# Mixing two heads of a state-space block together on alternate column halves of the matmul array

## The chip, the core and the metric

The kernel runs on one core of a Trainium2 chip, in one launch. The metric is device microseconds of one execution; the kernel before has a median of 2592.53 us over 3 runs (2590.75 to 2593.39). All of the arithmetic around the change is fp32.

## What is computed

The reference is a chain of two models over 256 tokens of width 1024: one block with a two-branch mixer (a convolution branch and a state-space branch with 32 heads) and a mixture of 64 experts, then two layers with attention, gated linear attention, another state-space mixer and a feed-forward net. The change lies in the state-space branch of the first block, whose core is:

```python
a_cs = jnp.cumsum(ad, axis=2)
...
seg = a_cs[:, :, :, None] - a_cs[:, :, None, :]
lmat = jnp.exp(jnp.where(causal, seg, -jnp.inf))
cb = jnp.einsum('bclgn,bcsgn->bclsg', cc, bc)
y_diag = jnp.einsum('bclsgr,bcsgrp->bclgrp', cb[..., None] * lmat, x)
...
y = y + d_skip.astype(f32)[:, None] * xh
y = y.reshape(bsz, seq, D_INNER).astype(n.dtype) * jax.nn.silu(z)
...
y = _rmsnorm(y.reshape(bsz, seq, SSM_GROUPS, gs), ssm_norm_g.reshape(SSM_GROUPS, gs))
```

Here `x` is the head's input times dt. There are 32 heads of 64 channels in 4 groups of 8. The reference goes by chunks of 64 tokens with a carried state; the kernel computes the same sums as a causal product over 128-token blocks: y of a head is its 64 columns of x times dt, against a weight matrix of tokens by tokens (decay times the group's cb).

## The kernel before, in words

Every engine runs its own instruction stream, in order, with semaphores between them. TensorE's stream for the first block is `mixer_pe`, VectorE's `mixer_ve`, ScalarE's `mixer_ac`, SyncE's `mixer_sp`; each has the same loop `for h in range(34)`, one step per head and two to drain.

In step h, in this order, TensorE issues: `decay(h)` (L431: the row of cumulated decays of head h, spread over 128 partitions by a 32-row product into a PSUM bank); a `filler` in three steps of four (eight products at L176 for the z and gate projections, which are independent of the heads); in every fourth step `ada_columns` (L342, eight records of one column, which read what ScalarE copied at L530) ; at h = 5, 13, 21 `prepare` of the next group (cb at L417 and L418, transposes of x at L171); `mix(h - 2)` (L443 and L444); in every fourth step `ada_rows` (L333: four strips of 32 columns in turn, twice, each 512 wide); at h = 10, 18, 26 the rest of a group's square sum (L201).

`mix(h)` waits until head h is weighed, then multiplies its x times dt (stationary, 128x64) by two pieces of its weight matrix, 256 and 128 columns wide. An even head writes partitions 0 to 63 of a bank, the odd head after it partitions 64 to 127 of the same bank. After the odd head the bank is read by VectorE, and for the upper two pairs of a group a square sum follows.

VectorE's step h: `decay(h)` (L753 to L755: three parts of the exponent of head h into one of four buffers `lb`, once head h-4 has been mixed), `weigh(h-1)` (L759), a few taps of the 31-tap convolution (L700), in some steps the ada sum (L676) and `prepare` (L737 to L745), and after an odd head y (L765, reads the bank) and y times silu(z) (L768); after a group its norm (L218, L777). ScalarE takes the exponent (L583, with a table load), evicts the filler (L568, L570), squares (L194), copies the ada rows (L530) and takes the root (L208).

The weights of fillers and ada rows come by DMA into four slots; SyncE issues a load when the slot's last user is done. PSUM has seven banks in rotation: `Ring.take` picks the bank that was taken longest ago and isn't open, and waits for its last reader. After the loop come the last fillers, the output projections (L488 to L490), the router, and the experts, whose 384 loads of 1 MB are issued by SyncE at L942.

Of the kernel before, what the change touches and what calls it, by code (L numbers as in the profile page):

```python
# [16 lines left out]
T = 256  # L17
# [162 lines left out]
def w_tile(w, k0, k1, c0, c1):  # L180
# [4 lines left out]
SQ = {"n1": 0, "y": 8, "ln": 24, "h": 32, "moe": 40, "in0": 48, "cq0": 56, "ckv0": 59, "mid0": 61, "in1": 69, "cq1": 77, "ckv1": 80,  # L185
      "mid1": 82}
ROOT = {"n1": 0, "y": 1, "ln": 5, "h": 6, "moe": 7, "in0": 8, "cq0": 9, "ckv0": 10, "mid0": 11, "in1": 12, "cq1": 13, "ckv1": 14, "mid1": 15}
# [9 lines left out]
def square_sum(k, e, g, r, first, last):  # L197
    e.wait_ge(*k.at("square", g + 1))
    if first and r:
        e.wait_ge(*k.at("root", r))  # L200
    e.matmul(k.pb[SUMS][:, 0:T], k.con("ones"), k.tiles(85 + g % 2, 1)[:, 0, :], start=first, stop=last).then_inc(k.s("squared_sum"), 1)  # L201
# [25 lines left out]
def fills_at(h):  # L227
    return h % 4 != 3
# [36 lines left out]
def mixer_slot(k, e, what, i, shape):  # L265

    n = LOADS.index((what, i))
    e.wait_ge(*k.at(f"slot{n % 4}", 16 * (n // 4 + 1)))
    return k.slot(n % 4, shape)
# [57 lines left out]
def ada_rows(k, e, ring, blk):  # L327
    w = mixer_slot(k, e, "ada", blk, [128, 8, 512])
    b = ring.take(("ada", blk))
    for i in range(2):  # L330
        for j in range(4):
            kt = 2 * j + i
            ins = e.matmul(k.pb[b][32 * j:32 * j + 32, :], k.sc[:, kt:kt + 1].to_broadcast([128, 32]), w[:, kt, :], start=(i == 0), stop=(i == 1))  # L333
    ins.then_inc(k.s("ada_rows"), 1)
    ring.until(b, *k.at("ada_row", blk + 1))


def ada_columns(k, e, ring, blk):
    b = ring.take(("mod", blk))
    e.wait_ge(*k.at("ada_row", blk + 1))  # L340
    for i in range(4):
        ins = e.matmul(k.pb[b][:, i:i + 1], k.scratch(17, 512)[:, 128 * i:128 * i + 128], k.con("first"), start=True, stop=True)  # L342
    ins.then_inc(k.s("ada_columns"), 1)
    ring.until(b, *k.at("mod", blk + 1))


def mixer_pe(k, e, emptied):
    m_ = Mix(k)
    n1, uc, xa, z = m_.n1, m_.uc, m_.xa, m_.z
    ring = Ring(e, [0, 1, 2, 3, 4, 5, 6], k.bank, emptied)  # L350
# [11 lines left out]
    def product(name, w, c0, cols=128):  # L362
        b = ring.take(name)
        return b, k.group(e, k.pb[b][0:cols, 0:T], [(w[:, i, c0:c0 + cols], rhs[i]) for i in range(8)])

    e.wait_ge(*k.at("n1", 8))
    for blk in range(2):
        w = mixer_slot(k, e, "b", blk, [128, 8, 512])
        for i in range(4):
            b, ins = product(("b", 4 * blk + i), w, 128 * i)  # L370
# [3 lines left out]
        for i in range(4):  # L374
            b, ins = product(("a", 4 * blk + i), w, 128 * i)
            ins.then_inc(k.s("mm_a"), 1)
            ring.until(b, *k.at("ut", 4 * blk + i + 1))
    for blk in range(6):
        w = mixer_slot(k, e, "x", blk, [128, 8, 512])
        for i in range(4):  # L380
            b, ins = product(("x", 4 * blk + i), w, 128 * i)
            ins.then_inc(k.s("mm_x"), 1)
            ring.until(b, *k.at("xt", 4 * blk + i + 1))
    b, ins = product(("dt", 0), mixer_slot(k, e, "dt", 0, [128, 8, 32]), 0, 32)
    ins.then_inc(k.s("mm_dt"), 1)
    ring.until(b, *k.at("dt", 1))
    fills = [0]
    sums = []

    def filler():  # L390
        n = fills[0]
        if n == 32:
            return
        fills[0] += 1
        if n % 4 == 0:
            w = mixer_slot(k, e, "f", n // 4, [128, 8, 512])
        else:
            w = k.slot(LOADS.index(("f", n // 4)) % 4, [128, 8, 512])
        b, ins = product(("f", n), w, 128 * (n % 4))
        ins.then_inc(k.s("mm_f"), 1)  # L400
        ring.until(b, *k.at("zg", n + 1))
# [3 lines left out]
    b = ring.take(("col", 0))  # L405
    e.wait_ge(*k.at("rest", 1))
    for i, x in enumerate((m_.dt[:, 0:128], m_.dt[:, 128:256], m_.cs[:, 0:128], m_.cs[:, 128:256], m_.rest)):
        ins = k.turn(e, k.pb[b][:, 32 * i:32 * i + 32], x, 32)
# [3 lines left out]
    def prepare(grp):  # L412
        bm, cm = xa[:, 16 + grp, :], xa[:, 20 + grp, :]
        b = ring.take(("cb", grp))
        p = k.pb[b]
        e.wait_ge(*k.at("xa", 24))
        e.matmul(p[:, 0:256], bm[:, 0:128], cm, start=True, stop=True)  # L417
        e.matmul(p[:, 256:384], bm[:, 128:256], cm[:, 128:256], start=True, stop=True).then_inc(k.s("cb"), 1)  # L418
        ring.until(b, *k.at("gt", grp + 1))
        for tt in range(2):  # L420
            b = ring.take(("xdt", 2 * grp + tt))
            for m in range(4):
                ins = k.turn(e, k.pb[b][:, 128 * m:128 * m + 128], xa[:, 4 * grp + m, 128 * tt:128 * tt + 128])
            ins.then_inc(k.s("x_turned"), 1)
            ring.until(b, *k.at("xdt", 2 * grp + tt + 1))

    def decay(h):
        b = ring.take(("cs", h))
        if h == 0:
            e.wait_ge(*k.at("col", 1))  # L430
        e.matmul(k.pb[b][:, 0:T], k.con("ident")[0:32, h:h + 1].to_broadcast([32, 128]), m_.cs, start=True, stop=True).then_inc(k.s("cs_row"), 1)  # L431
        ring.until(b, *k.at("decay", h + 1))

    def mix(h):
        grp, hh = h // 8, h % 8
        lbuf, xd = m_.lb[h % 4], m_.xdt[grp % 2]
        if hh % 2 == 0:
            sums.append(ring.take(("y", h // 2)))
        yp = k.pb[sums[-1]]
        o = 64 * (hh % 2)  # L440
        e.wait_ge(*k.at("weighed", h + 1))
        e.wait_ge(*k.at("xdt", 2 * grp + 2))
        e.matmul(yp[o:o + 64, 0:T], xd[:, 0, hh, :], lbuf[:, 0:256], start=True, stop=False)  # L443
        e.matmul(yp[o:o + 64, 128:T], xd[:, 1, hh, :], lbuf[:, 256:384], start=False, stop=True).then_inc(k.s("mixed"), 1)  # L444
        if hh % 2 == 1:
            ring.until(sums[-1], *k.at("y", h // 2 + 1))
            if hh >= 5:
                i = hh // 2 - 2
                square_sum(k, e, SQ["y"] + 4 * grp + i, ROOT["y"] + grp, i == 0, False)

    def rest_of_sum(grp):
        for i in (2, 3):
            square_sum(k, e, SQ["y"] + 4 * grp + i, ROOT["y"] + grp, False, i == 3)

    prepare(0)
    for h in range(34):
        if h < 32:
            decay(h)
        if fills_at(h):
            filler()  # L460
        if h % 4 == 1 and h < 32:
            ada_columns(k, e, ring, 4 + h // 4)
        if h % 8 == 5 and h < 24:
            prepare(h // 8 + 1)
        if h >= 2:
            mix(h - 2)
        if h % 4 == 0 and h < 32:
            ada_rows(k, e, ring, 4 + h // 4)
        if h >= 10 and h % 8 == 2:
            rest_of_sum(h // 8 - 1)  # L470
# [3 lines left out]
    b = ring.take(("mean", 0))  # L474
# [6 lines left out]
    def halved_product(n, w, c0, x, kt, late):  # L481

        b = ring.take(("tail", n))
        (wl, wh), (xl, xh) = w, x
        for j in range(kt):
            if late:
                e.wait_ge(*k.at(late, 8 * j // kt + 1))
            e.matmul(k.pb[b][:, 0:T], wh[:, j, c0:c0 + 128], xh[:, j, :], start=(j == 0), stop=False)  # L488
            e.matmul(k.pb[b][:, 0:T], wl[:, j, c0:c0 + 128], xh[:, j, :], start=False, stop=False)  # L489
            ins = e.matmul(k.pb[b][:, 0:T], wh[:, j, c0:c0 + 128], xl[:, j, :], start=False, stop=(j == kt - 1))  # L490
        ins.then_inc(k.s("mm_tail"), 1)
        return b

    for j in range(8):
# [7 lines left out]
        for i in range(cols):  # L502
            n = (TAIL_GROUPS[j - 1] if j else 0) + i
            b = halved_product(n, w, 128 * i, x, kt, late)
# [1927 lines left out]
def build(nc, a, out):  # L2432
    with ExitStack() as ctx:
        k = Kernel(nc, ctx, a, out)
        with nc.Block() as block:
# [10 lines left out]
            @block.tensor  # L2446
            def _(e):
                emptied_by = {}
                mixer_pe(k, e, emptied_by)
                moe_pe(k, e, emptied_by)  # L2450
                layer_pe(k, e, 0, emptied_by)
                layer_pe(k, e, 1, emptied_by)
# [98 lines left out]
```

## Time and profile before

| | |
|---|---|
| median of 3 runs | 2592.53 us (2590.75 to 2593.39) |
| span of the profiled execution | 2593.9 us |
| PE (TensorE) busy | 2171.7 us, 84% |
| DVE (VectorE) busy | 1030.7 us, 40% |
| ACT (ScalarE) busy | 677.7 us, 26% |
| DMA | 631.45 MB, mean 243 GB/s |
| the loop over heads | from 193.65 us (first L431) to 371.38 us (end of the last L444) |

In the rows below PE is TensorE's matmuls, PEld its weight loads, SPq SyncE's queue. An fp32 product appears as two records, each a pass over all of its columns. A record's duration goes from its start to the end of its drain, so records in a row overlap, and what one costs is read from start to start. "A <- B" says that A's engine stood idle until B released it; "issue" says that the profile shows no releaser. Times are microseconds from the start of the span.

### The profile page before, as it was taken

Reading aid. Unit: us, or ns where it says so; the run is one execution under the profiler, and the core shown is the slowest. Engines: PE = TensorE matmul, PEld = TensorE weight load, DVE = VectorE, ACT = ScalarE, POOL = GpSimd, SP = SyncE. Lnnn points to the kernel's source line nnn. Section 1 sums busy time; section 2 is a strip of 40 time slices with the busy share of each in tenths; the row PEclk is TensorE's granted clock in tenths of the full one; section 3 lists DMA queues with packets and bytes.
Section 4 is the critical chain, followed back from the end, with each engine's and each line's share of the span. In section 5 each row is a group of like instructions: output and inputs, shape, how many; then the busy total and the mean of one; then the engine's idle time right before and its main releaser. Section 6 shows DMA issues by size and latency. Waiting matters only on the chain.

```text
span 2593.9 us, 31929 instructions
## 1 busy us (share of the span) xinstructions
PE 2171.7 (84%) x13027; PEld 1588.3 (61%) x13027; DVE 1030.7 (40%) x2121; ACT 677.7 (26%) x1054; POOL 28.1 (1%) x47
## 2 busy tenths in 40 slices
PE   7999999876666666666667689979999999889999
PEld 4886679833322333233333266758899867668999
DVE  1577865510010010001010146772565257753653
ACT  2125665300000000000000122631554224623542
POOL 0000000000000000000000200000000200000000
PEclk8999999888888887888888899989999999999999
DMA  8443544599999999999999823214345424223442
GB/s 326 146 149 130 187 166 159 207 380 421 421 385 422 421 421 421 421 421 421 421 421 419 322 61 139 107 40 157 135 174 185 135 82 147 98 98 130 162 179 99
DMA packets 174501, 631.45 MB, mean 243 GB/s; under 512 B 10816, under 2 KB 28768, under 8 KB 125200
## 3 DMA queue, kind: packets, MB, share of 16 engines
q1 hardware_dynamic: 173008, 628.07, 61.8%
q0 software_dynamic: 1344, 1.28, 0.3%
q8 instruction: 106, 1.74, 0.3%
q14 instruction: 43, 0.35, 0.0%
HBM read 628.28 MB, written 1.05 MB: 243 GB/s over the span
## 4 chain that ended last, share of the span: by engine, by line
PE 57%; DMA 27%; DVE 10%; ACT 3%; SPq 2%; issue 1%; DVEq 0%; ACTq 0%
DMA ring<-in_w 26%; PE pb L176 23%; PE pb L1771 5%; PE pb L1772 5%; PE pb L1773 5%; PE pb L1055 4%; PE pb L1029 4%; SPq L942 2%; PE pb L1721 1%; PE pb L490 1%; PE pb L489 1%; PE pb L488 1%; DVE ar L2290 1%; PE pb L201 1%; DMA ring<-in_w_ada 1%
## 5 line engine op out<-in xcount | busy, mean ns | idle before, releaser
L176 PE MATMUL pb<-ar,ring 128*128 128x256 f32 (+1 forms) x2896 | 670.5, 391 | 49.8 <-ACT ar L1927 16.0
L176 PEld LDWEIGHTS pb<-ar,ring 128*128 128x128 f32 (+1 forms) x2896 | 554.8, 194 | 155.6 <-issue 54.7
L1029 PE MATMUL pb<-ring,ar 128*32 128x512 f32 x2048 | 277.0, 696 | 124.7 <-DMA ring<-in_w 124.1
L1771 PE MATMUL pb<-act,parts 128*128 128x256 f32 x1152 | 331.7, 288 | 12.1 <-DVE act L2375 12.1
L1772 PE MATMUL pb<-act,parts 128*128 128x256 f32 x1152 | 328.1, 285 | 0.0
L1773 PE MATMUL pb<-act,parts 128*128 128x256 f32 x1152 | 328.1, 285 | 0.0
L1055 PE MATMUL pb<-ring,ar 128*32 128x512 f32 x1024 | 172.1, 833 | 124.3 <-DMA ring<-in_w 124.3
L1029 PEld LDWEIGHTS pb<-ring,ar 128*32 128x32 f32 x2048 | 75.2, 125 | 306.0 <-issue 305.3
L1771 PEld LDWEIGHTS pb<-act,parts 128*128 128x128 f32 x1152 | 223.4, 194 | 13.3 <-issue 12.9
L1772 PEld LDWEIGHTS pb<-act,parts 128*128 128x128 f32 x1152 | 223.4, 194 | 0.4
L1773 PEld LDWEIGHTS pb<-act,parts 128*128 128x128 f32 x1152 | 223.2, 194 | 0.0
L1849 DVE TENSOR_TENSOR parts<-ring,parts 128x2048 fp32r<-128x2048 f32 x72 | 161.8, 2288 | 111.3 <-ACT parts L1842 111.3
L1055 PEld LDWEIGHTS pb<-ring,ar 128*32 128x32 f32 x1024 | 46.8, 146 | 237.5 <-issue 235.6
L1252 DVE TENSOR_TENSOR ar<-ar,pb 128x512 f32<-128x512 f32 x16 | 11.0, 688 | 425.4 <-PE pb L1029 425.4
L1106 ACT ACTIVATE ar<-pb 128x512 f32<-128x512 f32 x16 | 9.6, 597 | 599.6 <-PE pb L1055 599.6
L176 PE MATMUL pb<-ar 128*128 128x128 f32 x512 | 126.5, 421 | 44.7 <-DVE ar L1229 42.5
L176 PEld LDWEIGHTS pb<-ar 128*128 128x128 f32 x512 | 123.4, 335 | 59.0 <-DVE ar L1229 56.7
L1842 ACT ACTIVATE parts<-ring 128x2048 fp32r<-128x2048 f32 x72 | 133.5, 1901 | 79.0 <-PE pb L1773 76.3
L1260 DVE COPY ar<-pb 128x512 f32<-128x512 f32 x16 | 11.1, 692 | 285.7 <-PE pb L1055 285.7
L700 DVE SCALAR_TENSOR_TENSOR ar<-ar,par 128x256 f32<-128x256 f32 x240 | 104.7, 478 | 0.0
L1100 ACT ACTIVATE ar<-pb 128x512 f32<-128x512 f32 x16 | 9.6, 598 | 319.2 <-PE pb L1029 319.2
L488 PE MATMUL pb<-act,parts 128*128 128x256 f32 x256 | 73.7, 288 | 0.0
(367 smaller groups left out, 2416.3 us busy)
## 6 DMA issues: line engine op xcount, KB each, us to landing
ring<-in_w SPq DMA_DIRECT2D x384, 1024.0 KB, 18.7
ring<-in_w_in SPq DMA_DIRECT2D x36, 2048.0 KB, 7.8
ring<-in_w_ff SPq DMA_DIRECT2D x32, 2048.0 KB, 8.7
ring<-in_w_ada SPq DMA_DIRECT2D x12, 2048.0 KB, 12.1
ring<-in_w_ssm_out SPq DMA_DIRECT2D x4, 2048.0 KB, 8.2
ring<-in_w_out SPq DMA_DIRECT2D x4, 2048.0 KB, 7.9
ring<-in_w_cv_out SPq DMA_DIRECT2D x2, 2048.0 KB, 8.3
ring<-in_w_mix_out SPq DMA_DIRECT2D x2, 2048.0 KB, 7.7
```

The lines of the kernel that those rows point to most:

```text
L176: ins = e.matmul(out, l, r, start=(i == 0), stop=(i == len(pairs) - 1))
L201: e.matmul(k.pb[SUMS][:, 0:T], k.con("ones"), k.tiles(85 + g % 2, 1)[:, 0, :], start=first, stop=last).then_inc(k.s("squared_sum"), 1)
L488: e.matmul(k.pb[b][:, 0:T], wh[:, j, c0:c0 + 128], xh[:, j, :], start=(j == 0), stop=False)
L700: made[m] = o.done(e.scalar_tensor_tensor(uc[:, m, :], ut[:, m, j:j + T], cw[:, m, j:j + 1], uc[:, m, :], ALU.mult, ALU.add), k.s("taps") ...
L942: e.dma_start(half_slot(k, n, [128, kt, 2048 // kt]), src).then_inc(k.s(f"expert{n % HALVES}"), 16)
L1029: ins = e.matmul(k.pb[b][32 * j:32 * j + 32, :], v.xg[i][:, kt, 32 * j:32 * j + 32], w[j][:, m, :], start=(kt == 0), stop=(kt == 7))
L1055: ins = e.matmul(k.pb[yb[c]][32 * j:32 * j + 32, :], v.ht[i][:, kt, 32 * j:32 * j + 32], w[j][:, m, 512 * c:512 * c + 512], start=(kt == 0 ...
L1771: e.matmul(k.pb[b][:, 0:T], wh[:, kt, c0:c0 + 128], xh, start=(first and kt == 0), stop=False)
L1772: e.matmul(k.pb[b][:, 0:T], wl[:, kt, c0:c0 + 128], xh, start=False, stop=False)
L1773: ins = e.matmul(k.pb[b][:, 0:T], wh[:, kt, c0:c0 + 128], xl, start=False, stop=(last and kt == 7))
L1842: o.done(o.e.activation(high[:, 4 * i:4 * i + 4, :], raw[:, 4 * i:4 * i + 4, :], ACT.Copy), k.s("ff_high"))
L1849: o.done(o.e.tensor_tensor(low[:, 4 * i:4 * i + 4, :], raw[:, 4 * i:4 * i + 4, :], high[:, 4 * i:4 * i + 4, :].bitcast(F32), ALU.subtract) ...
```

## The change

`mix(h)` becomes `mix_pair(h)`, which runs in odd steps alone, for heads h-3 and h-2 together. It takes the bank then, waits for the odd head's weighing (and with it for the even head's), and issues the four products in the order: first piece of the even head, first piece of the odd head, second piece of the even head, second piece of the odd head. So the output alternates between partitions 0 to 63 and 64 to 127 of the bank, that is between the two column halves of the array. The two last products each count up the semaphore `mixed`, as the two heads did before. The reader of the bank and the square sum are as before. No other engine's code changes.

```diff
-    def mix(h):
-        grp, hh = h // 8, h % 8
-        lbuf, xd = m_.lb[h % 4], m_.xdt[grp % 2]
-        if hh % 2 == 0:
-            sums.append(ring.take(("y", h // 2)))
-        yp = k.pb[sums[-1]]
-        o = 64 * (hh % 2)
-        e.wait_ge(*k.at("weighed", h + 1))
-        e.wait_ge(*k.at("xdt", 2 * grp + 2))
-        e.matmul(yp[o:o + 64, 0:T], xd[:, 0, hh, :], lbuf[:, 0:256], start=True, stop=False)
-        e.matmul(yp[o:o + 64, 128:T], xd[:, 1, hh, :], lbuf[:, 256:384], start=False, stop=True).then_inc(k.s("mixed"), 1)
-        if hh % 2 == 1:
-            ring.until(sums[-1], *k.at("y", h // 2 + 1))
-            if hh >= 5:
-                i = hh // 2 - 2
-                square_sum(k, e, SQ["y"] + 4 * grp + i, ROOT["y"] + grp, i == 0, False)
+    def mix_pair(h):
+        grp, m = h // 8, h // 2
+        b = ring.take(("y", m))
+        e.wait_ge(*k.at("weighed", h + 2))
+        e.wait_ge(*k.at("xdt", 2 * grp + 2))
+        for tt in range(2):
+            for i in range(2):
+                ins = e.matmul(k.pb[b][64 * i:64 * i + 64, 128 * tt:T], m_.xdt[grp % 2][:, tt, h % 8 + i, :],
+                               m_.lb[(h + i) % 4][:, 256 * tt:256 + 128 * tt], start=(tt == 0), stop=(tt == 1))
+                if tt:
+                    ins.then_inc(k.s("mixed"), 1)
+        ring.until(b, *k.at("y", m + 1))
+        if h % 8 >= 4:
+            i = h % 8 // 2 - 2
+            square_sum(k, e, SQ["y"] + 4 * grp + i, ROOT["y"] + grp, i == 0, False)
...
-        if h >= 2:
-            mix(h - 2)
+        if h >= 2 and h % 2 == 1:
+            mix_pair(h - 3)
```

## Rows read from the trace of the kernel before

**Rows 1.** The page, 40 slices of 65 us: busy tenths of PE and of DMA.
```profile
PE   7999999876666666666667689979999999889999
...
DMA  8443544599999999999999823214345424223442
```

**Rows 2.** Table by stretch: length, busy PE, PEld, DVE, ACT, POOL, PEclk, DMA share, GB/s.
```profile
193.00:246.00 53.00, 52.31 (x271) 36.77 (x270) 36.93 (x104) 30.91 (x40) 0.00 (x0) 1.00 0.44 160
246.00:290.00 44.00, 42.76 (x215) 29.52 (x214) 35.06 (x94) 26.52 (x34) 0.00 (x0) 1.00 0.40 145
...
473.00:1470.00 997.00, 674.80 (x4126) 330.05 (x4124) 117.91 (x379) 46.20 (x87) 0.00 (x0) 0.83 0.98 405
```

**Rows 3.** Waits, 193 to 373 us: total us, times, longest us.
```profile
DVE ring L753 <- PE pb L431: 20.1, 12, 3.4
...
PE pb L431 <- DVE ar L765: 2.3, 3, 0.8
PE pb L443 <- issue: 1.4, 3, 0.5
```

**Rows 4.** Timeline of PE: start, us, line, tiles, count, [idle before <- releaser].
```profile
226.50 0.69 PE L431 MATMUL pb<-ar,const 32*128 32x256 f32 x2 [0.69 <-DVE ar L765]
...
259.37 0.62 PE L443 MATMUL pb<-ring 128*64 128x256 f32 x2 [0.46 <-issue]
...
266.17 0.95 PE L342 MATMUL pb<-const,ring 128*128 128x1 f32 x8
...
270.33 0.69 PE L431 MATMUL pb<-ar,const 32*128 32x256 f32 x2 [0.78 <-DVE ar L765]
...
275.40 0.69 PE L431 MATMUL pb<-ar,const 32*128 32x256 f32 x2
...
281.72 0.65 PE L443 MATMUL pb<-ring 128*64 128x256 f32 x2
282.20 0.38 PE L444 MATMUL pb<-ring 128*64 128x128 f32 x2
282.51 1.92 PE L333 MATMUL pb<-ring,misc 128*32 128x512 f32 x16
284.37 0.69 PE L431 MATMUL pb<-ar,const 32*128 32x256 f32 x2
...
353.83 0.95 PE L342 MATMUL pb<-const,ring 128*128 128x1 f32 x8
```

**Rows 5.** Chain of waits after the loop: start, us, what, count.
```profile
373.64 17.27 PE pb L176 x80
```

**Rows 6.** Groups by line, 193 to 373 us: busy us, mean ns of one.
```profile
L443 PE MATMUL pb<-ring 128*64 128x256 f32 x64 | 20.6, 403 | 1.4 <-issue 1.4
...
L333 PE MATMUL pb<-ring,misc 128*32 128x512 f32 x128 | 15.4, 598 | 0.0
...
L444 PE MATMUL pb<-ring 128*64 128x128 f32 x64 | 12.2, 273 | 0.0
```

**Rows 7.** Timeline of ACT: the ada copies of steps 12 and 28.
```profile
265.12 0.60 ACT L530 ACTIVATE ring<-pb 128x512 f32<-128x512 f32 x1
...
351.80 0.60 ACT L530 ACTIVATE ring<-pb 128x512 f32<-128x512 f32 x1
```

**Rows 8.** Timeline of DVE, steps 11 to 17.
```profile
258.72 0.55 DVE L759 TENSOR_TENSOR ring<-ring 128x384 f32<-128x384 f32 x1
...
269.81 0.47 DVE L765 SCALAR_TENSOR_TENSOR ar<-ar,par,pb 128x256 f32<-128x256 f32 x1
...
276.13 0.35 DVE L753 TENSOR_SCALAR ring<-pb,misc 128x128 f32<-128x128 f32 x1 [1.50 <-PE pb L431]
...
285.10 0.35 DVE L753 TENSOR_SCALAR ring<-pb,misc 128x128 f32<-128x128 f32 x1 [1.85 <-PE pb L431]
```

**Rows 9.** Waits of SyncE's DMA queue, 180 to 520 us: total us, times, longest.
```profile
SPq L942 <- PE pb L490: 13.5, 2, 11.4
```

**Rows 10.** Table by stretch, columns as in rows 2.
```profile
20.00:34.00 14.00, 13.36 (x65) 5.17 (x54) 0.33 (x2) 1.19 (x2) 0.00 (x0) 0.51 1.04 387
44.00:494.00 450.00, 443.34 (x2448) 364.87 (x2446) 286.47 (x659) 195.17 (x281) 0.00 (x0) 1.00 0.46 166
```

**Rows 11.** Timeline of PE's weight loads at the start of the kernel.
```profile
19.38 0.16 PEld L333 LDWEIGHTS pb<-ring,misc 128*32 128x32 f32 x8 [3.48 <-DMA ring<-in_w_ada]
```

More of the change, by code:

```diff
@@ L387, in mixer_pe @@
     fills = [0]
-    sums = []
     def filler():
```

## The prediction, made blind

> **What bounds the kernel now.** I read from coarse to fine. The page's slices come first: the loop that is changed lies in the fourth to sixth slice of 65 us, where the DMA engines are far from full; from the ninth on they are full for some 900 us [rows 1]. The table by stretch gives the loop itself: from 193 to 246 us PE is busy 52.31 of 53 us and from 246 to 290 us 42.76 of 44 us, at full clock, with VectorE (DVE) at 36.93 and 35.06 [rows 2]. So PE is the first limit, DVE the second. In the whole loop PE waits by name for only two things: three times for DVE L765 (2.3 us, a PSUM bank) and three times "issue" ahead of L443 (1.4 us); DVE waits 20.1 us for PE's L431 in the same time [rows 3]. From step 6 the loop repeats every eight steps (L431 at 226.50 and 270.33 [rows 4]), and each repeat has one stretch in which ScalarE (ACT) and DVE set the pace (the norm of a group, then its next weights, up to the bank wait at 270.33) and one in which PE does.
>
> **The price of a mixing product now.** Each fp32 product is two passes. The 80 passes of 128x256 that follow the loop take 17.27 us, 0.216 us each [rows 5]; half as many columns cost 0.108. A head's four passes stream 2 x 0.216 + 2 x 0.108 = 0.65 us; in the loop it takes from 281.72 to 282.51, 0.79 us [rows 4]. The 0.14 us over is the change of tile shape, in and out.
>
> **What a pair will cost.** The trace of before has no two column halves side by side, but it has four column quarters: L333 writes four 32-column strips of one bank in turn, each with its own moving operand. Its 16 passes of 512 columns would stream 16 x 0.432 = 6.9 us one after another; they take from 282.51 to 284.37, 1.86 us, that is four rounds of 0.432 and 0.13 for the shape change [rows 4], though each record lasts 598 ns [rows 6]. So alternating strips run together at the full rate, loads of weights included. Bounds for a pair: 0.79 us (halves together, as one head now) and 0.79 + 0.65 = 1.44 (halves one after another). I take 0.79 to 0.80, since L333 differs from it only in the width of the strip. By the Trainium skill ("TensorE: Matmul & The Clock Gate", section "Measured speedup vs the span model") three column strips gained 2.38 times, not three; by that share two halves would gain 1.59, a pair would cost an estimated 0.96 us, and the sum below would shrink by 13 x 0.17 to 10.0 us; the trace shows 3.7 of four at L333, and I go by the trace.
>
> **What moves.** An even head's product leaves its step (h+2) and joins the odd head's (h+3). The instructions are the same, 64 passes at L443 and 64 at L444 [rows 6]; no DMA, no ACT or DVE instruction changes. The wait at the odd step is the one that was there (the odd head weighed); the even step loses its wait. Behind the pair on PE stand the square sum, the ada rows and the next L431, as before. Who waits for the even head: DVE's decay(h) of even h needs head h-4, now mixed in PE step h-1. But decay(h) also needs L431 of step h, which PE issues after that, so this wait never ends last: cost nothing. The buffers of x times dt are refilled at step 13 or later and need heads mixed by step 9: nothing. The odd head's y is read by DVE after the pair, as before: 0.01 us. The y bank is taken at the odd step, so the rotation of the seven banks shifts. I went through it: L431 of steps 6, 14 and 22 gets the bank of the L431 before it, long read, in place of the y bank just mixed, so the three waits for L765 (0.69 to 0.78 us) go; every other bank that is taken had its reader at least half a microsecond earlier.
>
> **The sum, by stretch of the loop.**
> A, steps 2 to 9 (PE sets the pace): four even heads leave, 4 x 0.79, and the bank wait at 226.50 of 0.69 goes: 3.85 us. DVE can follow, since it stands idle for PE in each of these steps (20.1 us in all [rows 3]).
> B, steps 10 to 17. Up to step 13 the chain through ACT and DVE holds: ACT's copy of the ada rows (L530) starts at 265.12 and ends at 265.72 [rows 7], bound by DVE's decay before it and not by PE; L342 needs it and now starts at 266.17 [rows 4]. So heads 8 and 10 and the 0.46 us wait at 259.37 (for DVE's weighing, 258.72 + 0.55 [rows 8]), 2.04 us together, bring L342 forward by 0.35 us only, and PE idles 1.7 us there instead. Then the bank wait of 0.78 goes and heads 12 and 14 leave: 0.35 + 0.78 + 1.58 = 2.71. Does DVE follow? Its L765 at 269.81 stays where it is; from there it waits 1.50 us at 276.13 and 1.85 at 285.10 for L431 [rows 8], 3.35 together, more than the 2.71. It becomes the limit for a moment at step 15 (1.50 of the 1.98 that PE gains by then), and PE sets the pace again by step 17.
> C, steps 18 to 25: the same rows 43.8 us later, 2.71.
> D, steps 26 to 33: again ACT's L530 (351.80 + 0.60) holds L342, now at 353.83, which can come to 352.5: 1.33; then heads 28 and 30: 1.58. No bank wait. 2.91.
> Sum 3.85 + 2.71 + 2.71 + 2.91 = 12.2 us. Unhidden it would be 16 x 0.79 and both waits, 2.3 + 1.4: 16.3 us. That is the lower bound of the time.
>
> **Does it reach the end?** After the loop PE runs 80 passes without a gap [rows 5], then the projections; their inputs, the last loads included, follow the loop. The expert stage is held by DMA (share 0.98 for 997 us [rows 2]), but SP issues its loads behind the projections: it waits for PE's L490 [rows 9]. So the stream starts earlier by the whole sum, and what follows moves with it. The profiled execution spans 2593.9 us, 0.05% over the median of the runs, 2592.53; the sum comes off the median: 2592.5 - 12.2 = **2580.3 us**.
>
> **Rivals.**
> 1, halves staggered: if passes go strictly in program order, both passes of one half come before the first of the other, which overlaps one pass only: 3 x 0.216 + 2 x 0.108 = 0.86 streaming, 0.216 more per pair. Thirteen pairs stand where PE sets the pace (4 in A, 3 each in B, C, D; the first of B, C and D is hidden): 13 x 0.216 = 2.8 less, 2583.1. Against it: L333's four rounds. By the Trainium skill (same page, "The mechanism", under part 3) matmuls start and end in strict program order; by that rule this rival would hold, and the 1.86 us of L333 speaks against it unless the passes are already issued in turns.
> 2, no overlap (the change doesn't do what it says): 13 x 0.65 = 8.5 less, 3.7 us gained, 2588.8. Against it the same rows; for it only that 64-column strips are untried here.
> 3, the gain is absorbed: the expert stream or a stage behind it keeps its time: 2592.5. Against it SP's wait [rows 9].
> 4, slower: the clock falls. PE's new idle of 1.7 us at L342 of steps 13, 21 and 29 is over twice the longest in the loop today (0.78), which cost no clock: 44 to 494 us is at 1.00, the 2.4 GHz level [rows 10]. But after PE waited 3.48 us for an ada load at 19.38 [rows 11], the 14 us from 20 to 34 ran at 0.51, the 1.2 GHz level [rows 10]. A fall as long as that loses 7 us of PE work, three of them 21: 2592.5 - 12.2 + 21 = 2601.3. It decides from 4.1 us each, 8.1 us at half clock. Against it: 1.7 is half of 3.48, with dense fillers on both sides.
>
> **How the numbers follow.** Forecast 0.80, staggered 0.05, no overlap 0.06, absorbed 0.05, slower clock 0.04. The range goes from the lower bound, 2576.2, to the staggered case with the spread of the runs, 2584.5, and leaves 0.15 out. A measurement of this kernel tells 0.2%, 5.2 us, from no change: forecast and staggered are faster (0.85), no overlap and absorbed within it (0.11), the clock slower (0.04).
>
> **What would show it.** In the trace after: L443 and L444 together as eight passes in about 0.8 us per pair, 16 times; no PE wait for L765 ahead of L431; a PE wait for ACT's L530 ahead of L342 of 1 to 2 us, three times; DVE's wait for L431 cut by about 10 us; the first of the 80 passes at 361.4 instead of 373.64, and the expert stage as long as now. A pair of 1.0 or 1.4 us is rival 1 or 2; a granted clock under 1.0 between 193 and 373 us is rival 4. The forecast fails if ACT, which I treat as late only at L530, is late elsewhere, or if DVE can't follow PE in A and B.

## The result, and the profile after

The changed kernel takes 2587.5 us (median of 8 runs, 2581.35 to 2588.93) where the kernel before took 2593.15 on the same chip (8 runs, 2590.75 to 2598.21): a ratio of 0.9967, 95% interval 0.9959 to 0.9976. The medians lie 5.65 us apart, and by the interval it is 0.24 to 0.41% faster. The forecast was 2580.3 us, with a range up to 2584.5: the sign is right, by the medians a little under half of the gain is there, and the time lies 3 us outside the range. The profiled execution is the slowest of the eight, 2588.93 us; it spans 2587.1 us against 2593.9. The names of lines are one to four lower behind the edit: L431 is now L430, L443 and L444 are both L440, L417 and L418 are L416 and L417, L530 is L528, L753 is L751, L765 is L763, L942 is L940.

The granted clock of TensorE on the page, 40 slices of 65 us, first before and then after:

```profile
PEclk8999999888888887888888899989999999999999
```
```profile
PEclk8999899888788888888888899999999999999999
```

One digit stands out: the fifth slice (about 259 to 323 us), in the middle of the loop, had a 9 and has an 8. What lies behind it must be looked for at a finer scale. First the waits, 193 to 373 us (total us, times, longest us), which answer to [rows 3]:

```profile
DVE ring L751 <- PE pb L430: 16.4, 10, 4.3
...
PE pb L342 <- ACT ring L528: 4.5, 3, 1.8
...
PE pb L201 <- ACT ar L194: 0.5, 1, 0.5
```

PE's three waits for a bank and its three waits ahead of the mixing products are gone. In their place stand three waits of L342 for ACT's L528. The groups by line of the same stretch (busy us, mean ns of one) answer to [rows 6]:

```profile
L440 PE MATMUL pb<-ring 128*64 128x256 f32 x64 | 11.4, 437 | 0.0
L440 PE MATMUL pb<-ring 128*64 128x128 f32 x64 | 6.7, 291 | 0.0
```

There are as many passes as before, and no idle time ahead of them. PE's timeline (start, us, line, tiles, count, [idle before <- releaser]) answers to [rows 4]:

```profile
209.87 0.87 PE L440 MATMUL pb<-ring 128*64 128x256 f32 x8
210.67 0.69 PE L430 MATMUL pb<-ar,const 32*128 32x256 f32 x2
...
256.55 3.72 PE L176 MATMUL pb<-ar,ring 128*128 128x256 f32 x16
262.11 1.46 PE L342 MATMUL pb<-const,ring 128*128 128x1 f32 x8 [1.84 <-ACT ring L528]
263.43 1.20 PE L416 MATMUL pb<-ar 128*128 128x256 f32 x2
264.42 0.64 PE L417 MATMUL pb<-ar 128*128 128x128 f32 x2
264.85 1.91 PE L171 MATMUL pb<-const,ar 128*128 128x128 f32 x8
266.69 1.55 PE L440 MATMUL pb<-ring 128*64 128x256 f32 x8
268.17 1.22 PE L430 MATMUL pb<-ar,const 32*128 32x256 f32 x2
269.32 5.41 PE L176 MATMUL pb<-ar,ring 128*128 128x256 f32 x16
...
308.20 1.02 PE L342 MATMUL pb<-const,ring 128*128 128x1 f32 x8 [1.84 <-ACT ring L528]
...
351.64 1.02 PE L342 MATMUL pb<-const,ring 128*128 128x1 f32 x8 [0.85 <-ACT ring L528]
```

Two things are to be seen. A pair of heads, eight passes, takes from 209.87 to 210.67, 0.80 us, as much as one head alone did. And from 262 us on everything takes longer for a while: the pair at 266.69 needs 1.48 us to the next start, and the 16 passes of L176 at 269.32 need 5.41 where those at 256.55 needed 3.72. ACT's timeline says what PE waited for at 262.11, and answers to [rows 7]:

```profile
261.37 0.60 ACT L528 ACTIVATE ring<-pb 128x512 f32<-128x512 f32 x1
```

The copy ends at 261.97; L342 starts 0.14 us later. The reason for the longer passes is in the table by stretch (columns as in [rows 2]), cut where the granted clock changes:

```profile
262.53:272.77 10.24, 10.24 (x36) 7.74 (x36) 8.04 (x23) 5.70 (x8) 0.00 (x0) 0.50 0.98 361
272.80:310.30 37.50, 35.66 (x192) 24.93 (x192) 28.77 (x77) 22.43 (x30) 0.00 (x0) 1.00 0.31 113
310.31:317.13 6.82, 6.82 (x24) 4.50 (x22) 6.21 (x17) 3.90 (x6) 0.00 (x0) 0.50 0.00 0
317.15:354.68 37.53, 36.68 (x197) 25.30 (x196) 25.84 (x70) 23.50 (x31) 0.00 (x0) 1.00 0.56 196
354.69:358.10 3.41, 3.41 (x10) 2.70 (x9) 1.11 (x4) 3.25 (x5) 0.00 (x0) 0.50 0.96 307
```

Before, the clock was granted in full from 44 to 494 us [rows 10]. Now it falls to 0.50, the 1.2 GHz level, three times, each time within 0.4 to 3.1 us of a place where PE stood idle for ACT: 10.24, 6.82 and 3.41 us, 20.5 together. PE is busy in the whole of each, so half of it is lost: 10.2 us. The DVE, which was to wait less for L430, waits longer right behind the first, for an L430 that the fall made late (same columns as [rows 8], whose 1.50 it answers to):

```profile
275.39 0.35 DVE L751 TENSOR_SCALAR ring<-pb,misc 128x128 f32<-128x128 f32 x1 [2.25 <-PE pb L430]
```

The end of the loop, in the chain of waits, answers to [rows 5]:

```profile
371.47 17.27 PE pb L176 x80
```

The loop (first L430 to the first of these 80 passes) went from 373.64 - 193.65 = 179.99 us to 371.47 - 193.78 = 177.69: 2.3 us won, where 12.2 were forecast. With the 10.2 that the clock lost it would be 12.5.

### The profile page after: what moved, and what is told of

It is laid out like the page before. It is cut to its first block, busy times and chain, and to the rows that moved or that the text cites. A ratio compares the mean times of both kernels' runs of the same rounds, so it can differ in the third digit from the quotient of the medians.

```text
span 2587.1 us, 31913 instructions
## 1 busy us (share of the span) xinstructions
PE 2169.7 (84%) x13027; PEld 1585.7 (61%) x13027; DVE 1030.9 (40%) x2121; ACT 677.4 (26%) x1054; POOL 28.1 (1%) x47
## 3 DMA queue, kind: packets, MB, share of 16 engines
q0 software_dynamic: 1344, 1.28, 0.3%
## 4 chain that ended last, share of the span: by engine, by line
PE 56%; DMA 27%; DVE 9%; ACT 4%; SPq 2%; issue 1%; DVEq 0%; ACTq 0%
DMA ring<-in_w 26%; PE pb L176 23%; PE pb L1769 5%; PE pb L1771 5%; PE pb L1770 5%; PE pb L1027 4%; PE pb L1053 4%; SPq L940 2%; PE pb L1719 1%; PE pb L488 1%; PE pb L487 1%; PE pb L486 1%; DVE ar L2288 1%; DMA ring<-in_w_ada 1%; PE pb L201 1%
## 5 line engine op out<-in xcount | busy, mean ns | idle before, releaser
L176 PE MATMUL pb<-ar,ring 128*128 128x256 f32 (+1 forms) x2896 | 674.0, 392 | 49.8 <-ACT ar L1925 16.0
L176 PEld LDWEIGHTS pb<-ar,ring 128*128 128x128 f32 (+1 forms) x2896 | 557.5, 195 | 157.2 <-issue 55.5
L1769 PE MATMUL pb<-act,parts 128*128 128x256 f32 x1152 | 331.8, 288 | 12.1 <-DVE act L2373 12.1
L176 PE MATMUL pb<-ar 128*128 128x128 f32 x512 | 126.6, 423 | 44.7 <-DVE ar L1227 42.5
L176 PEld LDWEIGHTS pb<-ar 128*128 128x128 f32 x512 | 123.6, 336 | 59.0 <-DVE ar L1227 56.7
## 6 DMA issues: line engine op xcount, KB each, us to landing
ring<-in_w_ada SPq DMA_DIRECT2D x12, 2048.0 KB, 12.3
```

The source lines that it names most:

```text
L176: ins = e.matmul(out, l, r, start=(i == 0), stop=(i == len(pairs) - 1))
L1769: e.matmul(k.pb[b][:, 0:T], wh[:, kt, c0:c0 + 128], xh, start=(first and kt == 0), stop=False)
```

## The experiments

Theory C: the change itself is worth what the sum said, and what is missing is the clock, which falls behind the new idle places of PE. Theory S: the clock falls because the loop is now too sparse as a whole, not because of those places. Theory D: the clock costs nothing that counts; ACT and DVE are late anyway. All edits are against the changed kernel but where another is named. A change in the loop is always by the profiled execution, against 179.99 us. In e1 to e4 the kernel before took 2594.13 us (12 runs, 2593.28 to 2599.71), in e5 to e8 2595.49 (16 runs, 2592.97 to 2598.62).

**e1_order: something else for PE to do while ACT copies.** In step h, PE takes the next group's preparation and the pair ahead of the ada columns, and DVE its part in the same order (`ada_add` behind `mix`, not printed here).

```diff
-        if h % 4 == 1 and h < 32:
-            ada_columns(k, e, ring, 4 + h // 4)
         if h % 8 == 5 and h < 24:
             prepare(h // 8 + 1)
         if h >= 2 and h % 2 == 1:
             mix_pair(h - 3)
+        if h % 4 == 1 and h < 32:
+            ada_columns(k, e, ring, 4 + h // 4)
```

> The changed kernel, with the ada columns (and VectorE's sum of them) put behind the next group's preparation and behind the pair, so that TensorE has work while ScalarE copies the ada rows. Theory C (TensorE's idle of 1.84 us at steps 13 and 21 and 0.85 us at step 29, ahead of the ada columns, lets the clock fall; 20.5 us at half clock cost 10.2 us): no stretch under 1.00 between 193 and 373 us, the first of the 80 passes near 360 instead of 371.3, time 2587.5 - 10 to 12 = 2575 to 2578 us. Theory S (the loop is too sparse for the high level once the pairs take half the time, idle or not): the clock still falls in the loop, about 2587 us. Theory D (the fall costs nothing, ScalarE and VectorE set the pace there, and it is they that are late): about 2586 us, with or without falls.

Measured: 2582.36 us (2576.42 to 2582.78), ratio 0.9948 [0.9934, 0.9961]. The loop is 11.5 us shorter than before. PE no longer waits at L342, but in two later steps it idles 1.01 us at L176, for the bank that ACT has not yet emptied; and at each of them the clock falls again, for 3.4 us: 0.8 us behind the end of the first, and 0.3 us ahead of the end of the second. Timeline of PE, then the table by stretch, of e1:

```profile
265.84 5.41 PE L176 MATMUL pb<-ar,ring 128*128 128x256 f32 x16 [1.01 <-ACT ar L566]
...
307.82 4.40 PE L176 MATMUL pb<-ar,ring 128*128 128x256 f32 x12 [1.01 <-ACT ar L568]
```
```profile
266.61:270.00 3.39, 3.39 (x10) 2.68 (x9) 3.29 (x11) 2.26 (x4) 0.00 (x0) 0.50 1.05 387
...
307.56:310.96 3.40, 3.14 (x7) 2.52 (x8) 3.30 (x10) 1.46 (x3) 0.00 (x0) 0.50 0.00 0
```

So the places of the falls moved with the idle places, which S does not give, and here idles of 1.01 us had a fall. C had expected no fall and 2575 to 2578 us; that was missed, since the order left these two idles. Half of the busy time in the two falls is 3.3 us; with the loop's 11.5 it makes 14.8: this order is itself worth some 2 us more.

**e2_filled: the same order and the same waits, but PE is not idle.** Useless products (their result is overwritten, the output is the same) fill most of the time in which PE waits for ACT.

```diff
-def ada_columns(k, e, ring, blk):
+def ada_columns(k, e, ring, blk, fill=0):
...
+    for _ in range(fill):
+        e.matmul(k.pb[b][:, 0:T], k.con("ones"), k.tiles(0, 1)[:, 0, :], start=True, stop=True)
...
-            ada_columns(k, e, ring, 4 + h // 4)
+            ada_columns(k, e, ring, 4 + h // 4, {13: 4, 21: 4, 29: 2}.get(h, 0))
```

> The changed kernel, with useless products ahead of the ada columns of steps 13 (8 passes of 128x256), 21 (8) and 29 (4), written to the bank that the ada columns then overwrite: TensorE waits for ScalarE as before but works meanwhile. Nothing else moves. C: no fall in the loop, the ada columns start at the same point of the chain, the 80 passes near 361, time about 2577 us. S: falls as in the changed kernel, about 2587 us. D: 2587 us even where the falls go.

Measured: 2579.83 us (2578.48 to 2584.53), ratio 0.9947 [0.9933, 0.996]; the loop is 12.27 us shorter. PE's timeline and the table by stretch of e2; the useless products are L341, the ada columns L344, the pair L442:

```profile
257.61 3.72 PE L176 MATMUL pb<-ar,ring 128*128 128x256 f32 x16
261.17 1.89 PE L341 MATMUL pb<-ar,const 128*128 128x256 f32 x8
263.09 1.05 PE L344 MATMUL pb<-const,ring 128*128 128x1 f32 x8
...
265.71 0.87 PE L442 MATMUL pb<-ring 128*64 128x256 f32 x8
...
267.13 3.72 PE L176 MATMUL pb<-ar,ring 128*128 128x256 f32 x16
```
```profile
194.85:362.57 167.72, 167.13 (x890) 119.39 (x890) 126.45 (x341) 107.03 (x138) 0.00 (x0) 1.00 0.47 167
```

The clock is full through the whole loop. This is the clearest of the runs: the ada columns start 68.24 us into the loop, as in the changed kernel (68.33), nothing on the path is taken away, work that nobody needs is added, and by the medians the kernel is some 8 us faster than the change alone. D is refuted: with the clock held, ACT and DVE keep up, and the loop is as much shorter as was forecast. S isn't told apart by this run, since the products also make the loop denser; e4, e5 and e7 do that.

**e3_not_alternating: the even head's two products first, then the odd head's.**

```diff
-        for tt in range(2):
-            for i in range(2):
+        for i in range(2):
+            for tt in range(2):
```

> The changed kernel with the two products of the even head issued first, then the two of the odd head: the delay alone, without alternation. All theories: a pair takes 0.79 + 0.65 = 1.44 us instead of 0.87. The idle ahead of the ada columns shrinks to about 1.2 us at step 13. C: falls fewer or shorter; with none the time is 2593.2 - 3.7 = 2589.5 us, and each us at half clock adds 0.5. S: the loop is as dense as before, so no falls, 2589.5 us.

Measured: 2586.68 us (2584.97 to 2587.58), ratio 0.9969 [0.9959, 0.998]. PE's timeline of e3:

```profile
212.43 0.88 PE L440 MATMUL pb<-ring 128*64 128x256 f32 x8
213.24 0.69 PE L430 MATMUL pb<-ar,const 32*128 32x256 f32 x2
```

0.81 us for the pair, not the 1.44 of two halves one after the other: the halves run side by side without the alternation, as soon as the two heads' products are next to each other. That was a miss of the expectation. So the alternation itself gains nothing at a pair; what counts is that the even head's products are put off until the odd head's follow them directly. The loop is 10.39 us shorter; one fall, behind the first idle of 1.85 us, none behind the second and third (1.84 and 0.85). With the 1.7 that it lost, 12.1. Table by stretch of e3:

```profile
266.62:270.03 3.41, 3.41 (x17) 2.24 (x15) 2.50 (x8) 1.47 (x2) 0.00 (x0) 0.50 1.05 387
270.05:365.95 95.90, 92.67 (x489) 66.00 (x488) 69.38 (x186) 62.23 (x81) 0.00 (x0) 1.00 0.45 157
```

**e4_idle_alone: the kernel before, with nothing but the idle time.** PE waits ahead of L342 of steps 13, 21 and 29 for a fill that GpSimd (otherwise without work here) starts when a certain filler has been multiplied. The heads stay apart.

```diff
+            if h in (13, 21, 29):
+                e.wait_ge(*k.at("paused", h // 8))
             ada_columns(k, e, ring, 4 + h // 4)
...
+    for n in (13, 19, 25):
+        e.wait_ge(*k.at("mm_f", n))
+        e.memset(k.scratch(19, 2048), 0.0).then_inc(k.s("paused"), 1)
```

> The kernel before, heads apart as they were, with an idle of about 2 us for TensorE ahead of the ada columns of steps 13, 21 and 29: GpSimd clears 2048 unused columns (1.8 us) once the filler of the step is done, and TensorE waits for that. The wait itself costs up to 2 us each, 6 us. C: the clock falls at these three places, for 3 to 10 us each, and the time is 2593 + 6 + 5 to 15 = 2604 to 2614 us. S: no fall, 2599 us. D: falls, but 2599 us.

Measured: 2605.74 us (2605.35 to 2606.56), ratio 1.0044 [1.003, 1.0058]. PE's timeline and table by stretch of e4:

```profile
269.90 1.05 PE L342 MATMUL pb<-const,ring 128*128 128x1 f32 x8 [1.92 <-POOL ring L849]
...
315.82 1.05 PE L342 MATMUL pb<-const,ring 128*128 128x1 f32 x8 [1.92 <-POOL ring L849]
...
363.26 1.05 PE L342 MATMUL pb<-const,ring 128*128 128x1 f32 x8 [1.92 <-POOL ring L849]
```
```profile
195.30:316.87 121.57, 115.42 (x578) 79.64 (x578) 89.81 (x242) 71.22 (x91) 3.60 (x2) 1.00 0.43 156
316.88:320.29 3.41, 3.41 (x13) 2.79 (x14) 1.84 (x6) 0.00 (x0) 0.00 (x0) 0.50 0.00 0
...
364.67:371.49 6.82, 6.82 (x17) 4.75 (x16) 2.24 (x6) 3.50 (x4) 0.00 (x0) 0.50 0.34 109
```

Falls behind two of the three idle places, none anywhere else. The loop is 11.15 us longer: three times 1.92 of idle and half of 10.2 at half clock make 10.9. The pairs are not needed for the fall: idle places of 1.92 us in the old loop have falls too, though not each time.

**e5_order_tables: e1, and ACT's copy earlier too.** On top of e1's order, ACT evicts the filler ahead of the exponent in steps with h % 4 = 1 and behind it otherwise, so that functions of one table stand next to each other.

```diff
     for h in range(34):
+        if fills_at(h) and h % 4 == 1:
+            filler()
...
-        if fills_at(h):
+        if fills_at(h) and h % 4 != 1:
             filler()
```

> As e1 (pairs; ada columns behind the preparation and the pair), and ScalarE evicts the filler before it takes the exponent in every second odd step (1, 5, 9, ...), so that two evictions stand side by side with one table load. In e1 TensorE still idled 1.0 us at steps 14 and 22, for the eviction of the step before (a bank), and the clock fell there for 3.4 us each time. C: with that eviction some 3 us earlier there is no idle in the loop but the last square sum's, no fall, and from the first L430 to the 80 passes the loop is 14 to 16 us shorter than before (11.5 in e1 plus 2 x 1.0 and 3.4): 2576 to 2579 us. S (too sparse): still falls, 2582 us or more, since the pairs are as dense as in e1. Rival to the reorder: exponents that come later hold the weighing, and TensorE waits for that instead: 2582 us or more without falls.

Measured: 2578.29 us (2576.37 to 2579.5), ratio 0.9936 [0.9923, 0.995], the best of all versions: 9 us better than the change, 17 better than before. The loop is 16.29 us shorter, with no useless work in it; table by stretch of e5:

```profile
193.24:356.94 163.70, 162.73 (x870) 116.16 (x870) 126.78 (x341) 86.17 (x122) 0.00 (x0) 1.00 0.48 171
```

PE is busy for 162.73 of 163.70 us at full clock; its idles in the loop are 0.5 us at the last square sum and twice 0.2 us ahead of a pair. ACT is busy for 20.9 us less than in e2 (86.17 against 107.03): 16 table loads fewer, 1.28 us each. Here the idle is removed at its cause.

**e6_order_tables_heads_apart: e5's moves in the kernel before, heads apart.** The same three edits as in e1 and e5, on the old mixing:

```diff
-        if h % 4 == 1 and h < 32:
-            ada_columns(k, e, ring, 4 + h // 4)
         if h % 8 == 5 and h < 24:
             prepare(h // 8 + 1)
         if h >= 2:
             mix(h - 2)
+        if h % 4 == 1 and h < 32:
+            ada_columns(k, e, ring, 4 + h // 4)
```

> The kernel before (heads apart) with the two moves of e5: what the moves are worth without pairs. They bring y of steps 9, 17 and 25 forward by 0.95 us, so at most 3 us and a few table loads: 2588 to 2593 us. If e5 is 10 us or more under this one, pairs are worth what the prediction's sum said once the clock holds; if the two are within 3 us, the moves are what counts.

Measured: 2602.31 us (2597.85 to 2606.11), ratio 1.0032 [1.002, 1.0044]: slower than before, where 2588 to 2593 was expected. The order alone gains nothing; without the pairs, PE waits for DVE in its place (L342 for L767: 3.5 us in three waits, the longest 1.41). So e5's gain is not the order's alone: it takes the pairs. The loop of the profiled execution is 1.0 us longer and shows no fall, though two idles of 1.4 us are in it; that execution took 2597.85, the fastest of the six. Why the others are 3 to 8 us slower is open: none of them has a trace, so falls behind these idles are not shown.

**e7_filled_but_21: e2 without its filling at step 21.**

```diff
-            ada_columns(k, e, ring, 4 + h // 4, {13: 4, 21: 4, 29: 2}.get(h, 0))
+            ada_columns(k, e, ring, 4 + h // 4, {13: 4, 29: 2}.get(h, 0))
```

> As e2 (useless products in the wait ahead of the ada columns), but at steps 13 and 29 alone; step 21 idles as in the changed kernel. C: one fall in the loop, behind the idle of step 21 (near 306 us), 3 to 10 us long; none at 13 and 29; the loop shorter than before by 12.3 less half the fall; 2581 to 2585 us. S: falls do not follow the idle; D: 2580 us, as e2, with or without a fall.

Measured: 2584.4 us (2583.74 to 2586.53), ratio 0.9961 [0.9947, 0.9974]. PE's timeline and table by stretch of e7 (the ada columns are L344 again, and ACT's copy L530):

```profile
303.14 1.64 PE L344 MATMUL pb<-const,ring 128*128 128x1 f32 x8 [1.85 <-ACT ring L530]
```
```profile
193.66:303.36 109.70, 107.82 (x576) 76.05 (x575) 88.13 (x239) 68.15 (x88) 0.00 (x0) 1.00 0.48 173
303.37:313.60 10.23, 10.23 (x37) 7.82 (x37) 7.84 (x22) 5.51 (x8) 0.00 (x0) 0.50 0.00 0
313.62:366.33 52.71, 52.18 (x273) 37.47 (x272) 30.82 (x82) 33.36 (x44) 0.00 (x0) 1.00 0.50 170
```

One idle place is left, and the only fall begins 0.23 us after it ends. Up to there PE is busy for 107.82 of 109.70 us, 0.983, more than in the loop before, which had no fall (175.85 of 179.99, 0.977): the loop isn't too sparse. With e4 (falls without pairs) and e5 (pairs without falls, and no useless products), S is refuted. The loop is 7.32 us shorter; with the 5.1 lost, 12.4.

**e8_changed_again: the changed kernel once more.** No edit; it was run beside e5 to e7, to see how the falls differ from one execution to the next.

> The changed kernel once more, on the chip of e5 to e7. C: falls behind the idles of steps 13, 21 and 29, not always all and not always as long, so a spread of some 7 us between executions, and a median near 2587 us.

Measured: 2587.5 us (2583.32 to 2592.42), ratio 0.9974 [0.9965, 0.9983]; by the medians that is 8.0 us under the kernel before beside it, where the first measurement had 5.65. Table by stretch of e8, whose profiled execution is the fastest of its 11:

```profile
263.76:270.58 6.82, 6.82 (x23) 4.50 (x22) 6.04 (x18) 3.81 (x6) 0.00 (x0) 0.50 1.05 388
...
308.13:311.54 3.41, 3.41 (x17) 2.10 (x15) 2.58 (x8) 1.42 (x2) 0.00 (x0) 0.50 0.00 0
```

Two falls instead of three, behind the same idles (1.85, 1.84), and none behind the 0.85 of step 29: 5.1 us lost instead of 10.2. This execution took 2583.32 us, the profiled one of the section above 2588.93: 5.6 apart, and the clock accounts for 5.1 of that. One is the slowest of its runs and the other the fastest, so the loss of a typical run probably lies between; the medians, 4.2 and 6.6 us short of the forecast's 12.2, roughly agree.

The kernels with pairs together, in us, each by its profiled execution; "lost" is half of PE's busy time at half clock in the loop:

| kernel | loop shorter by | lost | sum |
|---|---|---|---|
| changed | 2.3 | 10.2 | 12.5 |
| e8, the same | 7.3 | 5.1 | 12.4 |
| e3, not alternating | 10.4 | 1.7 | 12.1 |
| e7, one idle left | 7.3 | 5.1 | 12.4 |
| e2, filled | 12.3 | 0 | 12.3 |
| e1, order | 11.5 | 3.3 | 14.8 |
| e5, order and tables | 16.3 | 0 | 16.3 |

In the first five, which have the same steps and the same waits but for what PE does meanwhile, the sum is 12.1 to 12.5 whatever the clock did. Theory C is shown. Of the 17 idle places of 0.85 us or more in the loops of the ten profiled executions, 11 had a fall at them or within 3.1 us behind, and no fall stands anywhere else; what decides between the 11 and the 6 stays open.

## Why the prediction came out as it did

**The price of a pair: right.** 0.79 to 0.80 us was taken, from L333's strips; 0.80 was measured. Rivals 1 and 2, staggered and no overlap, fall with it. The price by 2.38 over three strips, from the Trainium skill ("TensorE: Matmul & The Clock Gate", "Measured speedup vs the span model"), an estimated 0.96 us for a pair, is not what the trace shows: here two halves together take the time of one.

**The reason against rival 1 was too weak.** I left it a way out, that the order of issue decides. e3's 0.81 us shows that it doesn't. The Trainium skill ("TensorE: Matmul & The Clock Gate", "The mechanism") has products start and end in strict program order, by which in e3 the odd head's first pass could not start before the even head's fourth, 2 x 0.216 + 0.108 = 0.54 us after its first; the pair would have taken an estimated 0.54 + 0.65 + 0.14 = 1.33 us. The measurement differs, and decides.

**The bank waits: right.** The three waits for L765 went, as worked out, and in the changed kernel no other wait for a bank took their place. (The view of [rows 3] has a third wait of PE that the prediction left out, 0.5 us at L201 at the end; it is the same before and after.)

**The sum by stretch: right at full clock.** From L431 of steps 2, 10 and 18 to the next of these, and from that of step 26 to the 80 passes, the loop is shorter than before by 3.92, 2.68, 2.68 and 2.99 us in e2; forecast were 3.85, 2.71, 2.71 and 2.91; together 12.27 against 12.2. In the changed kernel the same stretches give 3.92, -2.27, -0.60 and 1.25. A is whole, since the first idle place is at step 13; B, C and D have the falls of 10.24, 6.82 and 3.41 us, and half of each, 5.1, 3.4 and 1.7, makes up the difference within 0.2.

**The step that failed: the sum of B, C and D, "PE idles 1.7 us there instead".** The idle itself was foreseen, and so was what ends it, ACT's L530: 1.7 us at steps 13 and 21, measured 1.84. At step 29 the sum's own terms leave 2.04 - 1.33 = 0.7, measured 0.85, though rival 4 speaks of 1.7 there too. The sum put the idle at nothing, as if PE only waited there instead of running ahead. Its cost is in what follows it: the dense work behind it ran at half clock, 20.5 us in the profiled execution and 10.2 in that of e8, which took 10.2 and 5.1 us off the 12.2.

**Rival 4 was the right mechanism with the wrong chance and length.** The prediction named its sign, a clock under 1.00 in the loop, but gave it 0.04, on the argument that 1.7 us is half of the 3.48 in [rows 11] and that dense work lies on both sides. The 3.48 is the idle of the weight loads; PE's own was 2.58 (the first line below), so that 1.7 is two thirds of it. And the trace of before has idles nearer to 1.7, behind the loop (the other lines). Timeline of PE, then the table by stretch, of before:

```profile
19.38 2.98 PE L333 MATMUL pb<-ring,misc 128*32 128x512 f32 x16 [2.58 <-DMA ring<-in_w_ada]
...
547.51 3.64 PE L1055 MATMUL pb<-ring,ar 128*32 128x512 f32 x32 [2.38 <-DMA ring<-in_w]
...
565.91 7.91 PE L176 MATMUL pb<-ar 128*128 128x128 f32 x32 [2.12 <-DVE ar L1229]
```
```profile
538.89:555.94 17.05, 8.91 (x80) 2.77 (x72) 1.38 (x2) 0.00 (x0) 0.00 (x0) 1.00 1.01 421
...
566.20:569.60 3.40, 3.40 (x15) 3.40 (x16) 0.00 (x0) 0.00 (x0) 0.00 (x0) 0.50 1.01 417
```

The idle of 2.38 us lies in a stretch at full clock; 0.3 us behind the one of 2.12, PE worked without a gap for 3.4 us at half clock. PE waits more often and longer there than in the loop, so these rows do not decide either; but they show that an idle of about 2 us could go both ways. Rival 4's price had to stand in the range. Its length was taken from the 14 us at 0.51 in [rows 10]; the falls lasted 3.4 to 10.2. The mean of the first execution, 20.5 / 3 = 6.8 us, costs 3.4 each, under the 4.1 from which I had said that it decides; hence a smaller gain and not a loss. Nothing in the prediction said that the falls would stay that short: that the sign came out right is in part luck. The Trainium skill ("TensorE: Matmul & The Clock Gate", "A second HAM failure mode: psum-queue depth-cycling") tells of a kernel in which small idles between groups of products, as banks are cycled, were frequent enough to send the clock back and forth. The trace agrees: in e1 both places of 1.01 us of waiting for a bank had a fall. This spoke against the change, and I didn't weigh it.

**DVE's wait for L431 "cut by about 10 us":** 20.1 to 16.4 in the changed kernel, since PE was late; 9.6 in e2, as forecast.

**Does it reach the end: yes.** From the first of the 80 passes to the first 32 of the next group in the chain it is 508.55 - 371.47 = 137.08 us after and 511.19 - 373.64 = 137.55 before: what the loop wins, the rest passes on. Rival 3 falls. The span shrank by 6.8 us, more than the loop's 2.3, and most of the rest lies between the 80 passes and the group that follows the expert stage in the chain: 1125.4 us before, 1121.9 after, 1121.0 to 1123.6 in e1 to e5, e7 and e8, and 1127.3 in e6. The heads are apart in e4 (1123.5) and in e6 (1127.3) alike, so it does not go by the change; a difference between executions fits this best, but that is argued, not shown.

## What to carry to other kernels

A stretch of PE work that is taken off ahead of a wait turns into idle time, and here idle time on an otherwise full PE was not free: ask what the clock does behind it, look through the whole trace for idles of that length, and if no row of the trace decides, keep the full price in the range. Look at the granted clock of the stretch, cut finely, before you look for a late engine. If the idle can't be removed at its cause (here by ACT's order, 2578.3 us), useless products in its place are cheap (2579.8 against 2587.5).

## What was not expected of the hardware

- How short an idle of PE can be and still have a fall at it or behind it, and how little certain the fall is. In the loops, places of 1.84 to 1.92 us had one 8 times in 10 (the changed kernel, e3, e4, e7, e8), 1.01 us twice in 2 (e1), 0.85 us once in 3 (the changed kernel, e3, e8), 1.40 us never in 2 (e6). The falls lasted 3.4 to 10.2 us, and the same place of the same kernel gave 10.2 in one execution and 6.8 in another.
- Two 64-column halves of the array run side by side also when one head's products are all issued ahead of the other's: 0.81 us for the pair in e3, 0.80 in turns.
- The changed kernel got some 8 us faster by 10 products whose results nobody reads (2579.8 us in e2 against 2587.5).
